# Weighted values and softmax sums of the main tiles from one matmul with values and ones side by side

**Trace summary.** The page is one execution under the profiler, slowest core; times in us unless marked ns, Lnnn a source line. Parts: engine busy times, 40 slices in busy tenths (PEclk is TensorE's granted clock), DMA queues, the critical chain, the costliest instruction groups (busy, mean ns, idle before and its releaser), DMA issues.

```text
span 4045.6 us, 62570 instructions; the slowest of 8 cores (4013.3 to 4045.6 us)
## 1 busy us (share of the span) xinstructions
PE 3439.2 (85%) x18172; PEld 1533.3 (38%) x18172; DVE 2264.4 (56%) x4005; ACT 1882.1 (47%) x3901; POOL 1791.5 (44%) x2215
## 2 busy tenths in 40 slices
PE   0648999998999899998999999988999768899677
PEld 0223344443434344443434343433434334343333
DVE  1135656565656566564656565655656438666375
ACT  0215545453636455553636464544546336455342
POOL 3134545444354445453553544454545334345332
PEclk9758999999999999999999999999999879999799
DMA  9894756467656755476656664585656255455365
GB/s 149 94 120 81 123 91 105 79 111 146 105 107 114 121 90 95 79 125 122 114 111 104 109 114 80 92 141 104 114 105 115 41 104 95 68 89 92 50 107 101
DMA packets 206943, 415.39 MB, mean 103 GB/s; under 512 B 33680, under 2 KB 86800, under 8 KB 206608
## 3 DMA queue, kind: packets, MB, share of 16 engines
q0 software_dynamic: 174560, 370.03, 57.3%
q1 hardware_dynamic: 32056, 41.37, 3.4%
HBM read 761.38 MB, written 20.84 MB: 193 GB/s over the span
## 4 chain that ended last, share of the span: by engine, by line
PE 64%; DMA 9%; DVE 9%; ACT 8%; issue 7%; POOL 2%; ACTq 0%; DVEq 0%; SPq 0%; POOLq 0%
PE pp L764 27%; PE pp L791 12%; PE pp L750 5%; DMA WU<-wada 4%; DMA WD<-wdn 4%; PE pp L513 3%; PE pp L534 3%; PE pp L525 2%; PE pp L712 2%; DVE SMP L1328 2%; PE pp L629 1%; PE pp L631 1%; PE pp L567 1%; DVE TMPF L1042 1%; DVE R L1249 1%
## 5 line engine op out<-in xcount | busy, mean ns | idle before, releaser
L764 PE MATMUL pp<-HTB,WU 128*128 128x512 bf16 x5632 | 1241.6, 380 | 3.6 <-DVE HTB L1036 3.6
L764 PEld LDWEIGHTS pp<-HTB,WU 128*128 128x128 bf16 x5632 | 549.2, 98 | 661.6 <-issue 7.7
L791 PE MATMUL pp<-ACTT,WD 128*128 128x512 bf16 x2816 | 680.0, 392 | 43.8 <-DMA WD<-wdn 39.9
L1301 DVE SCALAR_TENSOR_TENSOR R<-pp,VEC,R 128x511 f32<-128x511 f32 x480 | 358.4, 747 | 339.9 <-ACT FH L964 339.9
L960 ACT ACTIVATE R<-pp,VEC 128x512 f32<-128x512 f32 x480 | 373.5, 778 | 272.7 <-PE pp L764 257.3
L1545 POOL TENSOR_TENSOR ACTT<-R 128x512 bf16<-128x512 f32 x240 | 303.1, 1263 | 425.4 <-ACT R L985 341.2
L791 PEld LDWEIGHTS pp<-ACTT,WD 128*128 128x128 bf16 x2816 | 271.4, 100 | 391.8 <-issue 113.6
L1306 DVE SCALAR_TENSOR_TENSOR R<-pp,VEC,R 128x510 f32<-128x510 f32 x480 | 337.0, 744 | 25.3 <-DVE R L1301 0.5
L927 ACT ACTIVATE XBCh<-pp 128x512 f32<-128x512 f32 (+1 forms) x66 | 39.0, 591 | 525.6 <-PE pp L713 525.6
L1528 POOL TENSOR_TENSOR TMPF<-TMPF,SZ 128x512 f32<-128x512 f32 (+1 forms) x66 | 83.3, 1262 | 451.4 <-DVE TMPF L1226 451.4
L1350 DVE SCALAR_TENSOR_TENSOR XT<-pp,MOD,XT 128x512 f32<-128x512 f32 x128 | 96.0, 750 | 321.9 <-PE pp L791 321.7
(11 more groups left out here) (251 smaller groups left out, 5305.4 us busy)
## 6 DMA issues: line engine op xcount, KB each, us to landing
WU<-wup POOLq DMA_DIRECT2D x352, 512.0 KB, 5.9
WD<-wdn POOLq DMA_DIRECT2D x256, 352.0 KB, 6.4
WIN<-win POOLq DMA_DIRECT2D x64, 514.0 KB, 15.4
WU<-wout POOLq DMA_DIRECT2D x128, 256.0 KB, 7.8
WU<-wada POOLq DMA_DIRECT2D x48, 512.0 KB, 10.3
XT<-xT SPq DMA_DIRECT2D x64, 256.0 KB, 5.2
yT<-XT SPq DMA_DIRECT2D x64, 256.0 KB, 3.5
NG<-tv SPq DMA_DIRECT2D x8, 256.0 KB, 3.6
```

The costliest lines, as they stand in the source:

```text
L764: mm = e.matmul(BK[bank][:, :], lhsT=WU[f % 4][:, k, u * 128:(u + 1) * 128], rhs=HTB[:, k, t.c0:t.c0 + 512], start=k == 0, stop=k == 7)
L791: mm = e.matmul(BK[bank][:, :t.NT], lhsT=WD[n % NWD][:, fi, :], rhs=src[:, hf * 11 + fi, :], start=hf == 0 and fi == 0, stop=hf == 1 and f ...
L1301: e.scalar_tensor_tensor(out=acc[:, u, 1:512], in0=src[:, u, 0:511], scalar=VEC[:, l, col + 1:col + 2], in1=acc[:, u, 1:512], op0=ALU.mult ...
```

**Starting point.**

| | value |
|---|---|
| time, median of 3 (lowest) | 4052.58 us (4043.02) |
| profiled execution, its time | 4047.54 us |
| its span on the slowest core | 4045.6 us |
| spans of the 8 cores | 4013.3 to 4045.6 us |
| mean granted clock of TensorE | 0.940 to 0.945 |
| TensorE busy | 3439.2 us, 85% |
| VectorE, ScalarE, GpSimd busy | 56%, 47%, 44% |
| chain that ended last | TensorE 64%, DMA 9%, VectorE 9%, ScalarE 8%, issue 7% |
| softmax sums (L712, L713) | 248 matmuls, mean 405 ns, and 128, mean 411 ns |
| weighted values (L735) | 248 matmuls, mean 401 ns |

**Task.**

```python
s = jnp.einsum('bnqgrd,bnkgd->bngrqk', qg, k) * (D ** -0.5) - slopes * dist
p = jnp.exp(s - m)
p = p / (jnp.sum(p, axis=-1, keepdims=True) + jnp.exp(sink - m))
o = jnp.einsum('bngrqk,bnkgd->bnqgrd', p.astype(v.dtype), v)
```

**Change tried.** The values `VB` get a block of 64 columns of ones between the two value heads. Group 0 multiplies with [values 0, ones], group 1 with [ones, values 1], 128 columns of weights each; a bank then holds the weighted values of a group in one half of its partitions and the sums in the other. The two banks are 2 and 3; the down-projection keeps 0 and 1. The sink's matmul adds to the half with the sums. ScalarE takes the logarithm of each bank's sums by itself (64 partitions each, moved to the other half), then one exponential over both; VectorE multiplies each group by itself. The sample tile keeps the old form. Some small tiles share memory to make room for the ones.

```diff
-        B_N, B_MOD, B_UPS, B_DN = 3, 1, 7, (0, 1, 2)
+        B_N, B_MOD, B_UPS, B_DN, B_PV = 3, 1, 7, (0, 1), (2, 3)
...
-        VB = R[:, 10368:11008].rearrange("p (b n) -> p b n", b=5)
+        VBO = R[:, 10368:11328].rearrange("p (b n) -> p b n", b=5)
+        VB = VBO.rearrange("p b (x n) -> p b x n", x=3)[:, :, 0:3:2, :]
...
         def pe_o(e, j, t, b):
+            if b == 0:
+                e.wait_ge(*on("vb", (j, t.nb - 1)))
...
+            if not t.sample:
+                pcs = pieces_of(t, b)
+                for g in range(2):
+                    o = BK[B_PV[g]]
+                    for r_ in room(B_PV[g]):
+                        e.wait_ge(*r_)
+                    for a in pcs:
+                        e.wait_ge(*on("pt", (j, b, g, a)))
+                        mm = e.matmul(o, lhsT=VBO[:, b + a, g * 64:g * 64 + 128], rhs=PT[:, a, g, :, :], start=a == pcs[0],
+                                      stop=a != pcs[0], skip_group_check=True)
+                        if a == pcs[0]:
+                            md = e.matmul(o[(1 - g) * 64:(2 - g) * 64, :], lhsT=ONESB[0:64, 0:64],
+                                          rhs=ESKHL[:, l, g * 4:(g + 1) * 4].unsqueeze(2).to_broadcast([64, 4, QB]),
+                                          start=False, stop=len(pcs) == 1, skip_group_check=True)
+                    (mm if len(pcs) > 1 else md).then_inc(*fill(B_PV[g], "pv" if g else "pv0", (j, b)))
+                return
...
-                    for a in pieces_of(t, b):
-                        e.wait_ge(*on("pt", (j, b, g, a)))
-                        e.matmul(o, lhsT=ONESB[:, 0:64], rhs=PT[:, a, g, :, :], start=a == pieces_of(t, b)[0], stop=False)
...
-                    for a in pcs:
-                        mm = e.matmul(o, lhsT=VB[:, b + a, g * 64:(g + 1) * 64], rhs=PT[:, a, g, :, :], start=a == pcs[0],
-                                      stop=a == 1)
...
         def ac_o(e, j, t, b):
...
-            e.activation(out=RD[:, :W4], in_=BK[B_DEN][:, :W4], func=AF.Ln).then_inc(*act("rl", (j, b), (B_DEN, "den", (j, b))))
+            else:
+                e.wait_ge(*on("pv0", (j, b)))
+                e.activation(out=RD[0:64, :], in_=BK[B_PV[0]][64:128, :], func=AF.Ln)
+                e.wait_ge(*on("pv", (j, b)))
+                e.activation(out=RD[64:128, :], in_=BK[B_PV[1]][0:64, :], func=AF.Ln).then_inc(*act("rl", (j, b)))
...
         def dv_o(e, j, t, b):
...
+            for g in range(2):
+                r = slice(g * 64, (g + 1) * 64)
+                e.tensor_tensor(out=HTB[r, 4:8, c0:c0 + QB], in0=BK[B_PV[g]][r, :].rearrange("p (m q) -> p m q", m=4),
+                                in1=RD[r, :].rearrange("p (m q) -> p m q", m=4), op=ALU.mult).then_inc(
+                    *dve("mixc" if g else "mixc0", (j, b), (B_PV[g], "pv" if g else "pv0", (j, b))))
...
         def prog_dve(e):
+            e.memset(VBO[:, :, 64:128], 1.0)
```

More of the change, by code:

```diff
@@ L140, in build @@
         SZ = SZ_[:].rearrange("p (b t) -> p b t", b=4)
-        R = sb("R", [128, 11008], BF16)
+        R = sb("R", [128, 11328], BF16)
         XS = [R[:, 0:3072].rearrange("p (c t) -> p c t", c=6), R[:, 0:384].rearrange("p (c t) -> p c t", c=6)]
@@ L179, in build @@
         BTOK = sb("BTOK", [128, 128], BF16)
-        CONVO = sb("CONVO", [128, 6, 3])
         CFS = sb("CFS", [128, 4, 22, 2, 2])
         CFH = sb("CFH", [128, 4, 88], BF16)
-        HC = sb("HC", [128, 22, 2, 2])
+        HC_ = sb("HC", [128, 88])
+        HC = HC_[:].rearrange("p (f u k) -> p f u k", f=22, u=2)
         HC2 = sb("HC2", [128, 22, 2])
@@ L188, in build @@
         ACS2 = [SMP[:, 288 + i * 128:416 + i * 128].rearrange("p (u j w) -> p u j w", u=2, j=4) for i in range(2)]
-        FEN = sb("FEN", [128, 1])
         GSB = sb("GSB", [128, 2, 128], BF16)
@@ L194, in build @@
         DECSEL = sb("DECSEL", [128, 4, 4])
-        SSQ = sb("SSQ", [128, 2])
+        SSQ_ = sb("SSQ", [128, 8])
+        SSQ, FEN = SSQ_[:, 0:2], SSQ_[:, 4:5]
         IDB = sb("IDB", [128, 128], BF16)
@@ L213, in build @@
         ANEG = sb("ANEG", [128, 2, 8])
-        ESK = sb("ESK", [64, 2, 8])
-        ESKT = sb("ESKT", [64, 2, 8], BF16)
+        ESK = HC_[0:64, 0:16].rearrange("p (l h) -> p l h", l=2)
+        ESKT = HC_[0:64, 16:24].bitcast(BF16).rearrange("p (l h) -> p l h", l=2)
         ESKHL = sb("ESKHL", [64, 2, 8], BF16)
@@ L221, in build @@
         CS = R[:, 0:96].bitcast(F32).rearrange("p (k s) -> p k s", k=8)
-        CSB = sb("CSB", [128, 8, 6], BF16)
+        CSB_ = sb("CSB", [128, 24])
+        CSB = CSB_[:].bitcast(BF16).rearrange("p (k s) -> p k s", k=8)
+        CONVO = CSB_[:, 0:18].rearrange("p (c k) -> p c k", c=6)
         IDF = TMPF[0][:, 0:128]
@@ L697, in pe_o @@
             W4 = 4 * QB
+            if b == 0:
+                e.wait_ge(*on("vb", (j, t.nb - 1)))
+                if t.sample:
+                    e.wait_ge(*on("vc", j))
+            if not t.sample:
[14 more added lines that the diff above has]
+                return
             for r_ in room(B_DEN):
@@ L701, in pe_o @@
                 o = BK[B_DEN][g * 64:(g + 1) * 64, 0:W4]
[L702 to L709, removed]
-                    for a in pieces_of(t, b):
-                        e.wait_ge(*on("pt", (j, b, g, a)))
-                        e.matmul(o, lhsT=ONESB[:, 0:64], rhs=PT[:, a, g, :, :], start=a == pieces_of(t, b)[0], stop=False)
+                e.wait_ge(*on("pt", (j, b, g)))
+                e.matmul(o, lhsT=ONESB[0:64, 0:64], rhs=PT[:64, 1, g, :, 0:64], start=True, stop=False, skip_group_check=True)
+                for s_ in range(4):
+                    e.matmul(o.rearrange("p (j q) -> p j q", j=4)[:, :, s_ * 16:(s_ + 1) * 16], lhsT=ONESB[:, 0:64],
+                             rhs=PT[:, 0, g, s_, 0:64].rearrange("p (j q) -> p j q", j=4), start=False, stop=False,
+                             skip_group_check=True)
                 mm = e.matmul(o, lhsT=ONESB[0:64, 0:64], rhs=ESKHL[:, l, g * 4:(g + 1) * 4].unsqueeze(2).to_broadcast([64, 4, QB]),
-                              start=False, stop=True, skip_group_check=t.sample)
+                              start=False, stop=True, skip_group_check=True)
             mm.then_inc(*fill(B_DEN, "den", (j, b)))
[L716 to L719, removed]
             for r_ in room(B_YP):
@@ L723, in pe_o @@
                 o = BK[B_YP][g * 64:(g + 1) * 64, 0:W4]
-                if t.sample:
-                    mm = e.matmul(o, lhsT=VB[:64, 1, g * 64:(g + 1) * 64], rhs=PT[:64, 1, g, :, 0:64], start=True, stop=False,
-                                  skip_group_check=True)
[L727 to L733, removed]
-                    for a in pcs:
-                        mm = e.matmul(o, lhsT=VB[:, b + a, g * 64:(g + 1) * 64], rhs=PT[:, a, g, :, :], start=a == pcs[0],
-                                      stop=a == 1)
+                mm = e.matmul(o, lhsT=VBO[:64, 1, g * 128:g * 128 + 64], rhs=PT[:64, 1, g, :, 0:64], start=True, stop=False,
+                              skip_group_check=True)
+                for s_ in range(4):
+                    mm = e.matmul(o.rearrange("p (j q) -> p j q", j=4)[:, :, s_ * 16:(s_ + 1) * 16],
+                                  lhsT=VBC[:, s_, g * 64:(g + 1) * 64],
+                                  rhs=PT[:, 0, g, s_, 0:64].rearrange("p (j q) -> p j q", j=4), start=False, stop=s_ == 3,
+                                  skip_group_check=True)
             mm.then_inc(*fill(B_YP, "pv", (j, b)))
@@ L827, in ac_vd @@
                 e.wait_ge(*on("vdt", (j, b)))
-                e.copy(out=VB[:QB, 1 + b, :], in_=BK[bank][:QB, 0:128]).then_inc(*act("vb", (j, b)))
+                e.copy(out=VB[:QB, 1 + b], in_=BK[bank][:QB, 0:128].rearrange("p (x n) -> p x n", x=2)).then_inc(*act("vb", (j, b)))
         def ac_xb(e, j, t, c):
@@ L923, in ac_o @@
             W4 = 4 * t.QB
-            e.wait_ge(*on("den", (j, b)))
             if b > 0:
                 e.wait_ge(*on("mixc", (j, b - 1)))
-            e.activation(out=RD[:, :W4], in_=BK[B_DEN][:, :W4], func=AF.Ln).then_inc(*act("rl", (j, b), (B_DEN, "den", (j, b))))
+            if t.sample:
+                e.wait_ge(*on("den", (j, b)))
+                e.activation(out=RD[:, :W4], in_=BK[B_DEN][:, :W4], func=AF.Ln).then_inc(*act("rl", (j, b), (B_DEN, "den", (j, b))))
+            else:
[3 more added lines that the diff above has]
+                e.activation(out=RD[64:128, :], in_=BK[B_PV[1]][0:64, :], func=AF.Ln).then_inc(*act("rl", (j, b)))
             e.wait_ge(*on("rl", (j, b)))
@@ L995, in prog_act @@
             e.activation(out=ANEG[:], in_=TVB[:, :, 8:16], func=AF.Exp).then_inc(*act("aneg", 0))
-            e.activation(out=ESK[:], in_=TVB[0:64, :, 24:32], func=AF.Exp).then_inc(*act("esk", 0))
+            e.activation(out=ESK, in_=TVB[0:64, :, 24:32], func=AF.Exp).then_inc(*act("esk", 0))
             e.wait_ge(*on("cs", 0))
@@ L1075, in dv_begin @@
                 e.tensor_copy(out=KT[:, 0:128], in_=KH[l][t.idx][:])
```

(18 more changed lines are left out.)

**Outcome.** Slower: a run takes 0.58% more time than it did.

The kernel became slower, by half a per cent. It took 4068.76, 4069.18 and 4073.74 us, against 4043.02 to 4052.58 us before: a ratio of 1.0058, 95% interval 1.0035 to 1.0081, about 23 us. The forecast was 4036 us.

The account below looks back on a forecast made before the run. TensorE was taken as the nearly always working engine in the 64 attention blocks. 36 us saved, 15 lost to waits, 3 gained, 8 lost to banks: 16 us less than 4052.6, so 4036 us, range 4014 to 4058.

Parts of the forecast that it names:

- Ten matmuls of a block, 2.32 us, become six of 1.76: 0.56 us less in each block.: Attention sums and values on TensorE: four fewer 512-column matmuls per block save 0.56 us, 36 us over 64 blocks.
- The second product costs VectorE 0.69 us.: Attention blocks: a half product costs as much as the whole, so VectorE gets another 0.69 us, against 0.81 us free.
- In the last blocks of 13 tiles just the 0.56 us are lost.: Last blocks where TensorE already waits for the Y4 chain: all 0.56 us saved is lost, in 13 blocks.
- The Y4 chain moves up by 0.3 us in the inner blocks, so 0.3 us are lost 27 times, 8 us.: Inner blocks: VectorE's chain through Y4 to the transposes moves up only about 0.3 us, losing 0.3 us in 27 blocks.
- The old wait for the product's bank, 12.5 us, goes, mostly into the next wait: 3 us gained.: TensorE's 12.5 us wait for the product's bank disappears, but mostly into the next wait, leaving 3 us gained.
- The down-projection in two banks costs 8 us.: Down-projection without bank 2: 0.8 us more for 7 fills at the end and a few a layer before, 8 us lost.
- The way to slower that the prediction named: VectorE's chain not moving up and bank waits in both layers: 36 us eaten, about 10 us added, 4062 us.

**Why the prediction was wrong.**

The forecast was 16 us less (4036 us, at most 4058); measured were about 23 us more. The main cause is the last block of each tile: cutting VectorE's product of weighted values and reciprocal sums into two halves puts 0.7 us more into a queue that everything behind the attention waits for, and the tile's end (from the block's sums and values to the next tile's input projection) grows by 1.81 us, in 13 ordinary tiles 23.5 us. With the last block alone put back into its old form, matmuls and product, the mean span of the cores fell by 23.3 us, from 4058.5 to 4035.2 (4030.2 before the change). With the product alone split in the kernel before, the tile's end grew by 1.17 us. Y4 below is VectorE's scaling of the state-space output, which comes right behind the product.

- *Ten matmuls of a block, 2.32 us, become six of 1.76: 0.56 us less in each block.* Right: 1.74 us.
- *The second product costs VectorE 0.69 us.* Right: 1.41 us for both. That this matters was seen; how much was not. With this split alone put into the kernel before, and no matmul saved, it took 1.0077 times as long (1.0055 to 1.0100).
- *In the last blocks of 13 tiles just the 0.56 us are lost.* This step failed: not only were the 0.56 us lost, the tile's end grew by 1.81 us. The prediction took the loss to be at most what TensorE had saved. But the wait can end later than before: VectorE had 0.44 us of slack ahead of Y4, and the second product takes 0.7. Y4 started 0.3 us later, counted from the first matmul of the block's sums and values, which put it just behind a border between two GpSimd instructions instead of just ahead of one. It ends only some 0.55 us behind the GpSimd instruction that it meets, and so it took 1.49 us instead of 0.75 (in the ninth tile). TensorE's wait there grew from 0.8 to 2.3 us in the mean.
- *What the prediction did not have at all: the clock.* After the longer wait the granted clock fell to its lower level over the output projection, 4.7 us for each tile instead of 1.3. With seven idle matmuls put into the wait the time at the lower clock was down to 1.2 us and the mean span fell by 7.6 us, although there was more work. The Trainium skill, "TensorE: Matmul & The Clock Gate", section "What's actually happening", has the clock set by how busy the array was recently. By that rule, filling the wait should keep the clock up, and the trace agrees (a granted clock of 1.00 in the ninth tile's wait and in the 8 us behind it, where it had been 0.92 and 0.66).
- *The Y4 chain moves up by 0.3 us in the inner blocks, so 0.3 us are lost 27 times, 8 us.* The size is near, the cause is another, and so it is partly luck: the stretch from the first block's sums and values to the last one's gained 0.89 us in each tile instead of 3 x 0.56 = 1.68, 10 us less in 13 tiles. In 7 of the tiles 1.60 us arrived; there the chain did move up (Y4 ended 8.2 us behind the block's first such matmul, and 8.6 before), and next to nothing was lost. In the 6 others only 0.08 us arrived. There TensorE waits for the weights of the down-projection, 5.6 us in each tile after the change and 4.5 before, which fits that TensorE came earlier and the transfers did not. In the mean of all 13 the wait for Y4 grew only by 0.2 us.
- *The old wait for the product's bank, 12.5 us, goes, mostly into the next wait: 3 us gained.* This step failed too: it went, and nothing was gained. Of these waits 10.5 us stood in the second tiles of the last pass, two in all, where no half of the down-projection follows directly on a block's values. A wait of 1.7 us for the bank became one of 2.0 to 2.3 us for Y4 in each of their blocks but the last, 6.6 us for each tile instead of 5.2. The time at the lower clock in their blocks went from 8.1 and 9.0 us to 15.8 and 16.6, and instead of gaining the two tiles lost 4.3 us. In the first tile, too, the next wait was worse. There Y4 took 4.50 us once and TensorE waited 5.24; the timeline of the slowest core shows it beside three GpSimd instructions:

```profile
285.36 0.65 POOL L1544 TENSOR_TENSOR HT<-HT,DECSEL 128x256 f32<-128x256 f32 x1
...
285.76 4.50 DVE L1264 SCALAR_TENSOR_TENSOR R<-TMPF,SSQ,NG 128x512 bf16<-128x512 f32 x1
285.94 1.92 POOL L1530 TENSOR_TENSOR RB<-TRIB,ADTH 128x1024 bf16<-128x1024 bf16 x1
287.79 1.92 POOL L1530 TENSOR_TENSOR RB<-TRIB,ADTL 128x1024 bf16<-128x1024 bf16 x1
...
290.51 0.58 PE L696 MATMUL pp<-IDB,R 128*128 128x128 bf16 x4 [5.24 <-DVE R L1264]
```

  It started in the first of them and got through only behind the third, 0.55 us after its end. On 4 of the 8 cores one Y4 of that tile took 3.8 us or more, and on none before. The tile lost 4.9 us in the mean of the cores; how much of it is this wait, no run shows.
- *The down-projection in two banks costs 8 us.* 5.9 us, all at the very end (0.68 us ahead of each of 7 fills), and none in the layer before. With two banks instead of three as the only change to the kernel before, the stretch behind the last up-projection was 6.0 us longer.

The way to slower that the prediction named, a VectorE chain that does not move up at all and bank waits in both layers, came out at 4062 us. In the last blocks the chain moved back instead, and the clock fell with it.

Open is how the loss in the second tiles of the last pass divides between the longer waits and the lower clock; no run took that apart. The clock has a part in it: with the last block in its old form, where such a tile ran its inner blocks at full clock, they followed each other at 16.8 us, and where the clock fell, at 18.1 to 19.6 us, with the same waits of 2.0 to 2.3 us in them. Open, too, is why the end got longer in 6 of the 13 ordinary tiles when the wait was filled (27.1 us) and when Y4 was put ahead of the product (27.4 us, beside 26.4 with the change). They are the tiles in which the squares of the next tile's norm wait for a transfer behind the last eviction of the down-projection. With Y4 ahead that eviction ended 0.5 us later, which fits; with the wait filled it did not, and the cause is not known.

**What to carry to other kernels.**

A saving on the engine that is busiest is worth something only up to the next wait, and an instruction added elsewhere can push that wait beyond where it was: compare the added time (0.7 us) with the slack ahead of the instruction that is waited for (0.44 us), not with the saving. Where a VectorE instruction with two SBUF operands runs beside a row of GpSimd instructions, its cost depends on when it starts: 0.3 us of delay cost 0.7 us more here. Look at the last block of a loop by itself: the mean over four blocks hides that it has one half of the down-projection behind it to cover a wait where the others have two.

**What the runs showed of the hardware.**

- The half products, 64 x 512 elements, took 0.69 us each, as the one of 128 x 512 did; ScalarE's logarithm took 0.59 us for 64 partitions and 0.60 for 128. Here a cut by partitions saved nothing and doubled the cost.
- Four matmuls with 64 columns of weights, two for each half of the output's partitions, went through in 0.56 us before the change (2055.16 to 2055.72), while the six of the sums, with two sink matmuls of another shape among them, took 1.76. After it the six that do both took 1.74. Four of ten matmuls were saved, but only a quarter of the time.
- A VectorE instruction with two inputs in SBUF (Y4, 0.74 us alone) that met a GpSimd instruction reading SBUF ended 0.54 or 0.55 us behind it in 96 of the 104 last blocks after the change, and took 1.20 to 1.49 us.
- Behind a wait of TensorE of 2.39 us, 1.64 us longer than before, the granted clock was at its lower level over most of the next 8 us (0.66 in the mean); with 1.5 us of idle matmuls in the wait it was 1.00. They brought more than they cost.
